# Delta rule set-up for three groups of chunks: key products first, first inverse factor on GpSimd

## The edit

It has two parts, and some renaming.

The set-up in `dsys`. The decays (VectorE's subtraction and ScalarE's exponentials) move into `dpre`: VectorE's before its first convolution, ScalarE's behind each of the first three copies; `d_A` gets a place of its own at the end of the work area, and `z_rn` shares that of `z_sq`. The list of steps begins with the products of all three groups ("g"), each group's in its own two level banks, then t_mat's blocks in two halves by direction ("t") for groups 0 and 1, then the attention matrix of group 0 ("a"). The groups' levels stand 0, 1 and 3 slots behind (`LATER`), and what is left of the set-up, for group 2 above all, and the decayed queries ("q") stand beside chosen slots (`BESIDE`). GpSimd makes the first factor and the first mask product as soon as a group's blocks are there. TensorE's first "zx" of a group now waits for its "a", since the attention product lies in the same bank.

The start of the attention stages. Cached keys and norm weights are loaded before the wait for the stage before, the cached values behind it under a semaphore of their own that is awaited only at the stage's end. The cached keys are turned, copied and subtracted behind tile 0 and not ahead of it.

Several semaphores are merged into one with a higher count (`ab_*`, `gla_zero`); the waits are for the same events. These lines are left out of the diff here.

```diff
-            if l == 0:
-                sp.dma_start(con[:, FIRST:], consts[:, FIRST:]).then_inc(sm("rest_in"), 16)
-                phase_seen(sp, n)
             d = sm("qkv_in")
             kc, vc = ((cache_attn_k, cache_attn_v), (cache_swa_k, cache_swa_v))[l]
             sp.dma_start(ck, kc[0, 0].rearrange("t g d -> t (g d)")).then_inc(d, 16)
-            sp.dma_start(vaug[:, :, CTX, 0:HD], vc[0, 0]).then_inc(d, 16)
             if l == 0:
                 sp.dma_start(wqk[:, 0:HD], qnorm_a[0].partition_broadcast(P)).then_inc(d, 16)
                 sp.dma_start(wqk[:, HD:2 * HD], knorm_a[0].partition_broadcast(P)).then_inc(d, 16)
+                sp.dma_start(con[:, FIRST:], consts[:, FIRST:]).then_inc(sm("rest_in"), 16)
+                phase_seen(sp, n)
+            sp.dma_start(vaug[:, :, CTX, 0:HD], vc[0, 0]).then_inc(sm("vctx_in"), 16)
             for t in range(NX, NT):
                 ada_load(sp, l, t)
 
...
         def qkv_in_count(l):
-            return (64, 96)[l]
+            return (48, 64)[l]
 
         def qkv_pe(pe, l):
-            pe.wait_ge(sm("qkv_in"), qkv_in_count(l))
-            pe.transpose(ps[:, 5, 128:256], ck, ident).then_inc(sm("ckT_ps"), 1)
             for t in range(1 - l, AHEAD_X):
...
+                if t == 0:
+                    pe.wait_ge(sm("qkv_in"), qkv_in_count(l))
+                    pe.transpose(ps[:, 5, 128:256], ck, ident).then_inc(sm("ckT_ps"), 1)
                 if t + AHEAD_X < NT:
...
         def qkv_act(act, l):
-            act.wait_ge(sm("ckT_ps"), l + 1)
-            keys_high(act, ps[:, 5, 128:256], CTX).then_inc(sm("ck_high"), 1)
             if l:
                 ada_first_act(act, l)
             ada_evac_act(act, l, 0)
             for t in range(NT + 1):
+                if t == 1:
+                    act.wait_ge(sm("ckT_ps"), l + 1)
+                    keys_high(act, ps[:, 5, 128:256], CTX).then_inc(sm("ck_high"), 1)
                 if t + AHEAD_X < NT:
                     ada_stats_act(act, l, t + AHEAD_X)
...
-            v.wait_ge(sm("ck_high"), l + 1)
-            keys_low(v, ps[:, 5, 128:256], CTX).then_inc(sm("ck_done"), 1)
...
-                if t:
+                if t == 0:
+                    v.wait_ge(sm("ck_high"), l + 1)
+                    keys_low(v, ps[:, 5, 128:256], CTX).then_inc(sm("ck_done"), 1)
+                else:
                     low_parts(t - 1)
             low_parts(NT - 1)
+            v.wait_ge(sm("vctx_in"), 16 * (l + 1))
             phase_end(v)
 
...
-        z_rn = er_.take(2 * NC2)
+        z_rn = z_sq
         z_e = er_.take(NC2)
         er2 = Region(r1)
-        d_A, d_W, d_K = (er2.take(2 * T).rearrange("p (i t n) -> p i t n", i=2, n=P) for _ in range(3))
+        d_A = Region(WORK - 2 * T).take(2 * T).rearrange("p (i t n) -> p i t n", i=2, n=P)
+        d_W, d_K = (er2.take(2 * T).rearrange("p (i t n) -> p i t n", i=2, n=P) for _ in range(2))
 
...
-            for n in range(4):
+            def decays(g):
+                N = NG * h + g
+                tiles = slice(NG * g, NG * g + 3)
+                act.wait_ge(sm("s_D"), N + 1)
+                for i in range(2):
+                    act.activation(d_A[:, i, tiles, :], d_A[:, i, tiles, :], ACT.Exp)
+                for i in range(2):
+                    mm = act.activation(d_Q[:, i, tiles, :], d_Q[:, i, tiles, :], ACT.Exp)
+                mm.then_inc(sm("s_E"), 1)
+
+            for n in range(3):
                 project(n)
+                decays(n)
+            project(3)
...
+            v.wait_ge(sm("s_rows_in"), 16 * (h + 1))
+            for g in range(NG):
+                for i, a in UNITS6:
+                    t = NG * g + a
+                    mm = v.scalar_tensor_tensor(d_A[:, i, t, :], d_Q[:, i, t, :], col(c_gc, i, t, h), cst("causal", i, P), ALU.subtract, ALU.min)
+                mm.then_inc(sm("s_D"), 1)
             for b in range(2):
...
-        STAGES_OF_GROUP = ["setup", "first"] + [x for k in range(1, NLEV) for x in (f"y{k}", f"zx{k}")] + ["cross1", "cross2", "w"]
+        STAGES_OF_GROUP = ["first"] + [x for k in range(1, NLEV) for x in (f"y{k}", f"zx{k}")] + ["cross1", "cross2", "w"]
+        LATER = (0, 1, 3)
+
+        BESIDE = {0: [], 1: [("t", 2, 0), ("a", 1, 0)], 2: [("t", 2, 1)], 3: [("a", 2, 0)], 7: [("q", 0, 0)], 9: [("q", 1, 0)], 11: [("q", 2, 0)]}
 
         def sys_steps():
 
-            for slot in range(len(STAGES_OF_GROUP) + NG - 1):
+            for g in range(NG):
+                yield "g", g, 0
+            for g in range(2):
+                yield "t", g, 0
+                yield "t", g, 1
+            yield "a", 0, 0
+            for slot in range(len(STAGES_OF_GROUP) + LATER[-1]):
                 for g in range(NG):
-                    n = slot - g
+                    n = slot - LATER[g]
                     if 0 <= n < len(STAGES_OF_GROUP):
                         name = STAGES_OF_GROUP[n]
                         if name[0] == "y" or name[:2] == "zx":
                             yield name.rstrip("12345"), g, int(name[-1])
                         else:
                             yield name, g, 0
+                yield from BESIDE.get(slot, [])
 
...
-        TK_AT = {x: n + 1 for n, x in enumerate((g, k + 1) for what, g, k in sys_steps() if what == "first" or (what == "y" and k < LAST))}
+        TK_AT = {x: n + 1 for n, x in enumerate(x for what, g, k in sys_steps() for x in (
+            [(g, 0), (g, 1)] if what == "t" and k == 1 else [(g, k + 1)] if what == "y" and k < LAST else []))}
+        SETUP_AT = {x: n + 1 for n, x in enumerate((what, g) for what, g, k in sys_steps() if what == "a" or (what == "t" and k == 1))}
+        NTK, NSETUP = len(TK_AT), len(SETUP_AT)
...
-                if what == "setup":
-                    if N:
-
-                        pe.wait_ge(sm("s_setup"), 4 * N - 1)
+                if what == "g":
                     for a in range(3):
                         toks = slice((t0 + a) * P, (t0 + a + 1) * P)
-                        pe.matmul(ps[:, KK, a * P:(a + 1) * P], d_kT[:, toks], d_kT[:, toks], start=True, stop=True)
-                        mm = pe.matmul(ps[:, KQ, a * P:(a + 1) * P], d_kT[:, toks], d_qT[:, toks], start=True, stop=True)
+                        pe.matmul(ps[:, y_bank(g), a * P:(a + 1) * P], d_kT[:, toks], d_kT[:, toks], start=True, stop=True)
+                        mm = pe.matmul(ps[:, z_bank(g), a * P:(a + 1) * P], d_kT[:, toks], d_qT[:, toks], start=True, stop=True)
                     mm.then_inc(sm("s_G_ps"), 1)
                 elif what == "first":
-                    pe.wait_ge(sm("s_setup"), 4 * N + 4)
+                    pe.wait_ge(sm("s_Tk"), NTK * h + TK_AT[g, 0])
                     for u in range(6):
                         for rows in HALVES:
                             mm = pe.matmul(ublock(ps[rows, y_bank(g), :], u), ublock(s_Z[g][rows], u), cst("ident_c")[rows], start=True, stop=True)
                     mm.then_inc(sm("s_X_ps"), 1)
                 elif what == "y":
                     pe.wait_ge(sm("s_X"), NX_ * h + X_AT[g, k])
-                    pe.wait_ge(sm("s_Tk"), NY * h + TK_AT[g, k])
+                    pe.wait_ge(sm("s_Tk"), NTK * h + TK_AT[g, k])
...
                     pe.wait_ge(sm("s_R"), NY * h + Y_AT[g, k])
                     if k > 1:
                         pe.wait_ge(sm("s_Zk"), NY * h + ZK_AT[g, k - 1])
+                    else:
+                        pe.wait_ge(sm("s_setup"), NSETUP * h + SETUP_AT["a", g])
                     for u in range(6):
...
-                if what == "setup":
-                    act.wait_ge(sm("s_setup"), 4 * N + 1)
-                    for i in range(2):
-                        mm = act.activation(d_A[:, i, tiles, :], d_A[:, i, tiles, :], ACT.Exp)
-                    mm.then_inc(sm("s_E"), 1)
-                    for i in range(2):
-                        mm = act.activation(d_Q[:, i, tiles, :], d_Q[:, i, tiles, :], ACT.Exp)
-                    mm.then_inc(sm("s_E"), 1)
-                elif what == "first":
+                if what == "first":
...
-                if what == "setup":
-                    if g == 0:
-                        v.wait_ge(sm("s_rows_in"), 16 * (h + 1))
-                    for i, a in UNITS6:
-                        t = t0 + a
-                        mm = v.scalar_tensor_tensor(d_A[:, i, t, :], d_Q[:, i, t, :], col(c_gc, i, t, h), cst("causal", i, P), ALU.subtract, ALU.min)
-                    mm.then_inc(sm("s_setup"), 1)
-                    v.wait_ge(sm("s_G_ps"), N + 1)
-                    v.wait_ge(sm("s_E"), 2 * N + 1)
+                if what == "t":
+                    if k == 0:
+                        v.wait_ge(sm("s_G_ps"), N + 1)
+                        v.wait_ge(sm("s_E"), N + 1)
                     for u, (i, a) in enumerate(UNITS6):
+                        if i != k:
+                            continue
                         t = t0 + a
                         for half in HALVES:
```

(24 more changed lines are left out.)

60 lines of the change are left out of this document (30 added, 30 removed).

## The computation

```python
qd = l2_norm(silu(conv(q))) * 128 ** -0.5     # kd likewise, vd without the norm
gc = cumsum(g)                                # log decay inside a chunk
decay = exp(where(i >= j, gc_i - gc_j, -inf))
t_mat = where(i > j, (k * beta) @ k.T * decay, 0)
u, w = solve(I + t_mat, [v * beta, k * beta * exp(gc)])
att = (q @ k.T) * decay
for each chunk:                               # the scan, s is 128 x 128
    v_new = u - w @ s
    o = (q * exp(gc)) @ s + att @ v_new
    s = s * exp(g_last) + (k * exp(g_last - gc)).T @ v_new
```

## The kernel as it stood

| what | us |
|---|---|
| median of 3 runs | 2298.0 |
| lowest and highest | 2295.71 and 2300.4 |
| the profiled execution | 2295.73 |
| its span, first to last instruction | 2293.9 |
| TensorE busy in the span | 1984.8 (87%) |
| VectorE busy | 941.9 (41%) |
| ScalarE busy | 787.1 (34%) |
| GpSimd busy | 162.6 (7%) |
| one head's dpre, dsys and dscan together | 167 |

### Profiler output for the unedited kernel

The page is one execution under the profiler, slowest core; times in us unless marked ns, Lnnn a source line. Parts: engine busy times, 40 slices in busy tenths (PEclk is TensorE's granted clock), DMA queues, the critical chain, the costliest instruction groups (busy, mean ns, idle before and its releaser), DMA issues.

```text
span 2293.9 us, 30145 instructions
## 1 busy us (share of the span) xinstructions
PE 1984.8 (87%) x12212; PEld 1312.1 (57%) x12212; DVE 941.9 (41%) x1899; ACT 787.1 (34%) x1663; POOL 162.6 (7%) x235
## 2 busy tenths in 40 slices
PE   2988999997999988997979998959958868868998
PEld 1654555543655544774647754448458467467476
DVE  2665444212322465334643321472462462562442
ACT  2452444511222224213535541234333323423431
POOL 0000000000000000000000000014014013023000
PEclk8997999998999999998989999979969969979999
DMA  7110000031000233432020022000200200101222
GB/s 287 37 62 14 0 1 1 1 114 55 1 1 1 75 116 133 150 127 85 10 67 1 1 77 77 23 28 3 48 6 6 59 2 17 47 2 54 84 97 96
DMA packets 61292, 118.38 MB, mean 52 GB/s; under 512 B 5048, under 2 KB 27724, under 8 KB 61025
## 3 DMA queue, kind: packets, MB, share of 16 engines
q1 hardware_dynamic: 40033, 57.53, 7.8%
q0 software_dynamic: 8640, 33.75, 4.2%
q10 hardware_dynamic: 12480, 25.17, 3.0%
HBM read 96.47 MB, written 19.96 MB: 51 GB/s over the span
## 4 chain that ended last, share of the span: by engine, by line
PE 76%; DVE 9%; ACT 4%; POOL 4%; DMA 3%; DVEq 2%; issue 1%; ACTq 1%; SPq 0%; PEldq 0%; POOLq 0%; PEld 0%
PE ps L535 8%; PE ps L1757 8%; PE ps L833 8%; PE ps L944 6%; PE ps L1001 5%; PE ps L1328 3%; PE ps L1353 3%; PE ps L1168 3%; PE ps L1169 3%; PE ps L1170 3%; PE ps L788 2%; PE ps L815 2%; PE ps L814 2%; POOL work L2082 2%; PE ps L802 2%; POOL work L2085 2%
## 5 line engine op out<-in xcount | busy, mean ns | idle before, releaser
L833 PE MATMUL ps<-work 128*128 128x512 f32 (+3 forms) x512 | 231.1, 534 | 0.0
L857 DVE TENSOR_REDUCE work<-ps 128x1 f32<-128x512 f32 (+2 forms) x272 | 145.3, 561 | 196.3 <-PE ps L788 195.6
L907 ACT ACTIVATE work<-ps 128x512 f32<-128x512 f32 (+3 forms) x256 | 132.2, 517 | 190.7 <-PE ps L815 141.7
L1757 PE MATMUL ps<-hT,wring 128*128 128x512 f32 (+1 forms) x576 | 188.7, 490 | 8.0 <-SPq L2110 5.6
L535 PE MATMUL ps<-wring,hT 128*128 128x512 f32 (+2 forms) x576 | 193.1, 493 | 0.0
L814 PE MATMUL ps<-qA,kA 128*128 128x512 f32 (+3 forms) x256 | 171.0, 668 | 2.1 <-ACT work L898 1.7
L1757 PEld LDWEIGHTS ps<-hT,wring 128*128 128x128 f32 x576 | 95.3, 192 | 102.8 <-issue 98.7
L535 PEld LDWEIGHTS ps<-wring,hT 128*128 128x128 f32 x576 | 109.1, 192 | 78.6 <-issue 70.4
L944 PE MATMUL ps<-hT,wring 128*128 128x512 f32 (+1 forms) x384 | 128.6, 497 | 4.0 <-DVEq L184 4.0
L1001 PE MATMUL ps<-wring,hT 128*128 128x512 f32 x288 | 125.8, 599 | 5.3 <-SPq L1547 3.4
L788 PE MATMUL ps<-kA,qA 128*128 128x128 f32 (+3 forms) x336 | 100.8, 350 | 27.0 <-DVE work L857 14.7
(11 more groups left out here) (291 smaller groups left out, 3523.3 us busy)
## 6 DMA issues: line engine op xcount, KB each, us to landing
work<-in_w_mod ACTq DMA_DIRECT2D x10, 2048.0 KB, 13.5
work<-in_x_sample SPq DMA_DIRECT2D x16, 512.0 KB, 8.0
wring<-in_w_in_even POOLq DMA_DIRECT2D x4, 2048.0 KB, 9.1
out_y_sample<-work SPq DMA_DIRECT2D x16, 512.0 KB, 3.1
work<-out_y_sample SPq DMA_DIRECT2D x16, 512.0 KB, 5.0
wring<-in_w_in_odd POOLq DMA_DIRECT2D x3, 2048.0 KB, 8.7
wring<-in_w_in_odd POOLq DMA_DIRECT2D x12, 512.0 KB, 6.5
yA_gated<-work SPq DMA_DIRECT2D x8, 576.0 KB, 3.3
```

The costliest lines, as they stand in the source:

```text
L833: pe.matmul(ps[:, 5 + c_, (qa - q0) * P:(qb - q0) * P], vaug[:, h // 4, kt, :], pT[i % 3][:, 0:(qb - qa) * P], start=(first and l == 0), s ...
L857: v.tensor_reduce(dst, src, AX.X, ALU.max).then_inc(sm("mx_used"), 1)
L907: act.activation(pT[i % 3][:, 0:n], ps[:, ST_BANKS[i % len(ST_BANKS)], 0:n], ACT.Exp, scale=0.125).then_inc(sm("p_done"), 1)
L1757: mm = pe.matmul(ps[:, PROJ_BANK[n], 0:m], w[:, k, b * P:(b + 1) * P], hT[:, k, o:o + m], start=(k == 0), stop=(k == KD - 1))
```

## Forecast, written ahead of the run

TensorE's chain bounds the kernel, idling in the system stage behind serial set-ups, then GpSimd's scalings. Four heads at 13.2 - 7.8 + 0.5 = 5.9 us give 23.6, plus 6.2 and 2.8: 32.6 us saved, 2264 us, range 2247 to 2286.

## Timing with the edit

Faster: a run takes 1.5% less time than it did.

The changed kernel takes **2264.0 us** (median of four executions, 2261.2 to 2266.7) against 2297.6 for the kernel before on the same chip: ratio 0.985, 95% interval 0.984 to 0.987, 33.6 us faster. Timed once more beside the experiments it took 2265.0 us (ratio 0.984, 0.982 to 0.987). The forecast was 2264, with 2247 to 2286 around it.

The account below looks back on a forecast made before the run.

Parts of the forecast that it names:

- Front: System stage up to GpSimd's scalings: group 2 starts 9.7 us earlier, the scalings of group 0 13.2 us earlier, per head.
- the five passes: System stage: five level passes already done when group 2 starts, 5 x 0.70 = 3.5 us more off the front.
- The factor's 2.2 us: System stage: GpSimd builds a group's first factor in about 2.2 us, two mask-sized products, a drain and handover to TensorE.
- Tail: From scalings' start to scan: group 2's last mask product waits behind both other groups' scalings; 29.6 against 21.85, 7.8 us longer.
- the half-clock passes that were named: Tail: TensorE starts at half clock after its wait; the pass costs +0.6 and a W product +1.1 us.
- Rival "starved": Tail: GpSimd's back-to-back scalings never let VectorE's query product in; gain only 1.5 us a head, 2281; chance 0.13.
- Rival "the first factor": System stage: first factor doesn't come sooner; each us over 2.2 costs 8 us in all, 2296 at 4.1 over; chance 0.05.
- Scan: Scan of each head: with TensorE busier just before, up to 2 us less time at half clock; 0.5 taken.
- Preparation: Preparation, now holding the decays: first convolution at most 2 us later, hidden by later idle time; cost nothing.
- The cover of 6.9 us: Preparation: VectorE's idle 3.44 us before each of the next two convolutions, able to absorb a later first one.
- Starts: Start of the attention stages: 6.2 us sooner in layer 0 and 2.8 us in layer 1.
- Sum: Whole kernel: 23.6 + 6.2 + 2.8 = 32.6 us off 2295.7, so 2263.1; with the median's 2.3, stated as 2264.

Follow-up runs that it names:

- the mask product moved ahead: Changed kernel with, in GpSimd's order alone, group 2's last mask product put ahead of group 1's scalings: 2232.4 us, ratio 0.970.
- the lengthened factor: Changed kernel with GpSimd's first product of every first factor made twice, and a drain more: 2276.2 us, ratio 0.989.
- the rows twice: Changed kernel with the broadcast of a head's decay rows made twice in series, VectorE waiting for the second: 2279.8 us, ratio 0.990.
- the two parts alone: Kernel before with only the new attention start: 2289.6 us; changed kernel with that start undone, leaving the delta rule part: 2274.9 us.
- the kernel with the query products last: Changed kernel with mask product ahead, state-key scalings early, and all six query products behind group 2's last identity addition: 2221.2 us, ratio 0.965.

## Looking back

### Why the forecast was right, point by point

- **Front, 13.2 us.** 14.2 in head 2. Group 2's first matmul 10.8 sooner (forecast 9.7), and 3.4 us more from the five passes (forecast 3.5). The factor's 2.2 us was measured at 1.95. The stage, at 72.6 us, is a little under the 73 to 75 given.
- **Tail, 7.8 us longer.** 7.7, the sum of two misses. The scalings with their meetings are 15.04 us instead of the 15.66 forecast (1.1 us of stretch, not 1.7), and behind the mask product 13.5 us instead of 13.0, with the half-clock passes that were named (1.55, 2.34, 2.76). The mechanism is shown by the mask product moved ahead.
- **Rival "starved".** The query products beside the scalings weren't held back: 1.08 and 1.01 us a pair. With them out of the way the scalings are at 3.5 us a block and the levels unchanged. The Trainium skill ("SBUF — State Buffer", section "SBUF: two separate sides") says that whoever starts first blocks the other for its instruction; the rows agree where a query product met a mask product (1.09 us instead of 0.54). They don't where one started 0.16 us after a scaling: it took 0.61 us, and the next scaling waited for it and for the second product (1.04 us instead of 0.60).
- **Rival "the first factor".** It didn't come true, but its price was too low: I had two factors on the path of a head and 8 us for each us; the lengthened factor shows 11 to 12, by the scalings' start in the trace.
- **Scan, 0.5 us.** 0.3 in three heads, 1.65 in head 0; there head 1's preparation, 64.11 instead of 62.63, took 1.5 back. Mis-sized, and not a gain by itself (below).
- **Preparation, nothing.** Right: the convolution came 17.9 us into the stage, inside the 0 to 2 us given, and was hidden. The cover of 6.9 us was counted too large for the profiled execution with the rows twice, where 1.40 us of each idle time is ScalarE's; by that run's median its size stays open.
- **Starts, 9.0 us.** 7.9 by the rows: 2.6 for 2.8 in layer 1, 5.3 for 6.2 in layer 0. Layer 1's number is right by two misses: the first tokens land 3.6 us after their issue, in both kernels, and not 5.0, so the statistics gained 4.4 us; and VectorE's wait for the cached keys, which the prediction didn't see, kept 1.7 of them. In layer 0 the term missed is ahead of the start: TensorE, which now waited for a weight load (it landed at 35.38 for 34.76, inside the 0 to 0.8 us given for the moved loads), ran the second sum in 5.53 instead of 3.63 us at a granted clock of 0.65 instead of 1.00, and the barrier came 1.6 us later (43.96 for 42.37).
- **Sum.** Heads 27.0 for 23.6, starts 7.9 for 9.0, in the profiled pair 6.0 lost elsewhere, to a load and the clock. By the medians of the two parts alone it is 24.4 and 9.7, each with an interval of 5 us to either side. The last step is wrong as written: 2263.1 and the 2.3 us of the median make 2265.4, not 2264. That the total came out within a microsecond is luck; the mechanism of front and tail is not.

### What to carry to other kernels

When a chain of set-ups is shortened by letting groups start out of step, look at every in-order queue for what the later group now stands behind: here one product of 0.84 us behind 15 us of scalings cost 6.2 to 6.7 us a head, and with one step moved in that queue's order the kernel gained nearly as much again as by the change (32.6 us, of which the tails show 25.6). A shorter path can come from the slower engine, if the faster one is then free to go on. And price a shared step by lengthening it: the count of how often it lies on the path (nearer three than two) was wrong on paper.

### What the runs showed of the hardware

- **Where the low clock falls decides what it costs.** A scan and the first 16 us of the preparation behind it, in the kernel with the query products last, then in the changed kernel (columns as in the first fence):

```profile
1711.00:1734.72 23.72, 21.55 (x168) 19.90 (x169) 9.30 (x34) 6.51 (x18) 0.00 (x0) 1.00 0.03 7
1734.72:1750.72 16.00, 16.00 (x37) 7.33 (x38) 4.00 (x18) 2.69 (x6) 0.00 (x0) 0.89 0.33 82
```

```profile
1735.74:1761.03 25.29, 23.11 (x168) 21.47 (x169) 9.30 (x34) 6.50 (x18) 0.00 (x0) 0.93 0.02 7
1761.03:1777.03 16.00, 16.00 (x49) 8.14 (x50) 4.03 (x18) 2.81 (x7) 0.00 (x0) 1.00 0.32 82
```

  A scan took either 25.2 to 25.6 us (granted clock 0.91 to 0.94) or 23.7 (0.99 or 1.00). All 21 of the first kind were followed by a preparation of 62.4 to 62.7 us; of 18 of the second kind, 11 were followed by one of 64.1 to 64.3. So of 1.65 us gained in a scan some 1.5 are in most cases gone at once. Over the whole of both preparations the clock is the same (0.92); in the long one a part of the low clock lies at the start, where TensorE is never idle and does 37 instead of 49 matmuls in 16 us; in the short one it lies at the end (0.68 in the last 14.6 us, where TensorE is busy for half of the time). (The run with the rows twice, whose preparations are changed, is left out of this count.)
- **Either engine can pay** when VectorE reads two SBUF tiles beside GpSimd: 1.67 us became 3.54 for six products of VectorE beside GpSimd's factor and first mask product, whose instructions stayed at 0.86 to 0.91; beside rows of scalings it was GpSimd that went from 6.94 to 8.10.
- **A drain on GpSimd** between two products showed 0.14 to 0.24 us.
- **Unchanged stages scatter.** Between the profiled executions, TensorE's arrival at the first delta head lies at 1441.2 and 1448.7 us with the old starts, and from 1432.0 to 1439.3 with the new ones. In the pair that I followed through, the jumps were a longer wait for a load and stretches of unchanged work at another granted clock. A term of some us is read inside its stage, not at the end of the kernel.
